# Starting a gMLP phase with three tiles in flight while the weights arrive

**Profiler page.** The page is one execution under the profiler, slowest core; times in us unless marked ns, Lnnn a source line. Parts: engine busy times, 40 slices in busy tenths (PEclk is TensorE's granted clock), DMA queues, the critical chain, the costliest instruction groups (busy, mean ns, idle before and its releaser), DMA issues.

```text
span 3005.1 us, 63535 instructions; the slowest of 8 cores (2996.6 to 3005.1 us)
## 1 busy us (share of the span) xinstructions
PE 2927.6 (97%) x23656; PEld 2096.5 (70%) x23656; DVE 1866.2 (62%) x2725; ACT 1455.5 (48%) x2084; POOL 708.7 (24%) x1023
## 2 busy tenths in 40 slices
PE   5999989999999999998999999999999999999998
PEld 3666667767768768676676666756686786776875
DVE  1554556657657558565666676666585675775764
ACT  3544544535436336352555546565363463553643
POOL 1221123213214123132010101024232332322322
PEclk8999999999999999999999999999999999999999
DMA  9788671110210211374122121259412021021011
GB/s 174 169 175 194 165 177 49 64 71 26 74 67 19 78 43 50 95 159 99 62 74 86 64 87 70 79 118 183 87 57 78 22 71 71 15 85 62 25 57 43
DMA packets 119565, 258.84 MB, mean 86 GB/s; under 512 B 11488, under 2 KB 57824, under 8 KB 119136
## 3 DMA queue, kind: packets, MB, share of 16 engines
q1 hardware_dynamic: 57024, 205.23, 19.7%
q0 software_dynamic: 62240, 49.55, 12.4%
HBM read 237.19 MB, written 67.11 MB: 101 GB/s over the span
## 4 chain that ended last, share of the span: by engine, by line
PE 95%; DMA 2%; ACT 1%; issue 1%; DVE 1%; POOL 0%; ACTq 0%; DVEq 0%; POOLq 0%; SPq 0%
PE ps L669 41%; PE ps L683 20%; PE ps L1084 7%; PE ps L1076 7%; PE ps L353 4%; PE ps L342 4%; PE ps L379 3%; PE ps L1110 3%; PE ps L1144 2%; PE ps L96 2%; DMA big<-a_w_in 1%; ACT big L1203 1%; PE ps L1116 1%; DMA big<-hin 1%; PE ps L367 0%
## 5 line engine op out<-in xcount | busy, mean ns | idle before, releaser
L669 PE MATMUL ps<-big 128*128 128x258 bf16 x11264 | 1244.9, 273 | 3.9 <-DVE big L486 3.8
L669 PEld LDWEIGHTS ps<-big 128*128 128x128 bf16 x11264 | 1095.5, 97 | 154.0 <-issue 4.5
L718 ACT ACTIVATE big<-ps,big 128x512 f32<-128x512 f32 x704 | 545.2, 775 | 693.3 <-PE ps L669 690.0
L840 POOL TENSOR_TENSOR big<-big 128x512 bf16<-128x512 f32 x352 | 448.9, 1276 | 1010.3 <-ACT big L725 1010.3
L683 PE MATMUL ps<-big 128*128 128x512 bf16 x2816 | 615.1, 379 | 0.0
L777 DVE SCALAR_TENSOR_TENSOR big<-ps,big 128x512 f32<-128x512 f32 x704 | 527.0, 749 | 129.2 <-ACT big L718 109.8
L780 DVE SCALAR_TENSOR_TENSOR big<-ps,big 128x512 f32<-128x512 f32 x704 | 528.5, 751 | 75.4 <-DVE big L777 2.7
L683 PEld LDWEIGHTS ps<-big 128*128 128x128 bf16 x2816 | 274.3, 98 | 322.0
L1203 ACT ACTIVATE big<-ps 128x512 bf16<-128x512 f32 (+2 forms) x368 | 289.1, 818 | 293.7 <-PE ps L1110 256.8
L788 DVE TENSOR_TENSOR big<-ps,big 128x1024 f32<-128x1024 f32 x64 | 78.4, 1225 | 446.7 <-PE ps L683 374.4
L142 ACT ACTIVATE big<-big 128x1024 bf16<-128x1024 f32 x192 | 202.0, 1053 | 286.3 <-DVE big L788 275.3
(11 more groups left out here) (70 smaller groups left out, 1848.7 us busy)
## 6 DMA issues: line engine op xcount, KB each, us to landing
big<-hmid SPq DMA_DIRECT2D x192, 512.0 KB, 3.9
hmid<-big SPq DMA_DIRECT2D x96, 512.0 KB, 2.9
big<-hin SPq DMA_DIRECT2D x64, 512.0 KB, 7.1
big<-f_w_in POOLq DMA_DIRECT2D x43, 512.0 KB, 14.0
hout<-big SPq DMA_DIRECT2D x32, 512.0 KB, 2.6
big<-f_w_down POOLq DMA_DIRECT2D x22, 512.0 KB, 37.9
big<-a_w_in POOLq DMA_DIRECT2D x4, 1024.0 KB, 27.7
big<-w_kv POOLq DMA_DIRECT2D x4, 1024.0 KB, 15.2
```

The lines of the kernel that those rows point to most:

```text
L669: ins = e.matmul(out, lhsT=self.up_weight(j, half, k), rhs=self.hnT[:, k, blk * 256:blk * 256 + 258], start=(k == 0), stop=(k == 7))
L718: e.activation(out=self.halves(acc), in_=self.shifted(t, j, half, 2), func=AF.Identity, scale=self.cw[:, f, 2:3], bias=self.cw[:, f, 3:4]) ...
L840: e.tensor_tensor(out=self.gated[:, j, :], in0=self.accG[n % 3], in1=self.accU[n % 3], op=ALU.mult).then_inc(self.s_prod, 1)
```

**Timings so far.**

| what | value |
|---|---|
| time, median of 3 runs | 3007.96 us (3007.04 to 3448.09) |
| profiled execution, its own time | 3006.67 us, span 3005.1 us |
| PE busy | 2927.6 us (97% of the span) |
| DVE, ACT, POOL busy | 62%, 48%, 24% |
| chain that ended last | PE 95%, DMA 2% |
| first of 40 slices (75 us): PE, PE clock | 5 tenths busy, 8 tenths of full clock |
| first loads of `a_w_in`: first U half starts, second U half starts, V starts | 16.82, 31.48, 43.92 us |
| square of 128 rows on ACT (L142), scale (L201), gelu of a 128x1024 unit (L403, L411) | 1.05, 1.10, 1.02 us |
| V normalization (L462), gain copy (L102), on DVE | 1.28, 1.22 us |

**Reference program.**

```python
def gmlp_mixer(h, w_in, v_norm_g, w_s, b_s, w_out):   # h here: rmsnorm(h, a_norm_g)
    z = jax.nn.gelu(h @ w_in)                 # 1024 -> 2048
    u, v = jnp.split(z, 2, axis=-1)
    v = rmsnorm(v, v_norm_g)
    w = jnp.where(mask[None], w_s, 0)         # 8 groups of 128 x 128, block-lower-triangular
    v = v.reshape(B, S // 128, 128, 8, 128)
    s = jnp.einsum('gij,bnjgc->bnigc', w, v) + b_s.T[None, None, :, :, None]
    out = u * s.reshape(B, S, 1024)
    return out @ w_out                        # added to the residual rows by the caller
...
h = h + gmlp_mixer(rmsnorm(h, a_norm_g), ...)
h = h + conv_ffn(rmsnorm(h, f_norm_g[0]), ...)
```

**Change tried.** The work before the loop now makes T and U of tiles 0, 1 and 2, then V of the same three tiles, and T of tile 3. In order on PE: T0, first half of U0, T1, first half of U1, second halves of U0 and U1, T2, U2, V0, V1, the transposes of `w_s`, V2, T3. Tiles 1 and 2 have their own `u`, `vn` and `hnT` places, partly in `ZONE_W` from piece 13 on, and the load of the pieces 12 and 13 at turn 7 waits for the product of turn 5. The turns 0 to 3 are: S0, U3, O0; S1, V3, T4, O1; S2, U4, O2; S3, V4, T5, O3. From turn 4 on the order is the old one. On SP the rows of tiles 1 and 2 are asked for ahead of `gvb` and `bsb`, then the rows of tile 3, and the other small parameters come last. On DVE `hnT` of tile 3 follows both V normalizations of tile 2 and stands ahead of the bias and product of turn 0; on ACT the squares and scales of tile 3 stand between the V work of tiles 1 and 2.

```diff
@@ -119,7 +119,6 @@
         e.tensor_scalar(out=self.ncb, in0=self.cb, scalar1=-1.0, scalar2=None, op0=ALU.mult).then_inc(self.s_scaled, 1)
 
     def sp_params(self, e, w):
-        e.dma_start(out=self.g_a, in_=w["a_gcol"][:, :]).then_inc(self.s_ga, 16)
         for l in range(2):
             e.dma_start(out=self.g_f[l], in_=w["f_gcol%d" % l][:, :]).then_inc(self.s_par, 16)
             e.dma_start(out=self.cw[l].rearrange("p a b -> p (a b)"), in_=w["f_cw%d" % l][:, :]).then_inc(self.s_par, 16)
@@ -243,7 +242,16 @@
 class PhaseA:
 
 
+
+
     NTL = NTOK // 256
+
+    U_IN = {0: 3, 2: 4}
+    V_IN = {1: 3, 3: 4}
+    T_IN = {1: 4}
+    ROWS_IN = {0: 4, 2: 5}
+    U_PLACE = {1: 1, 2: 2, 4: 1}
+    U_BEFORE = {3: 0, 4: 1, 5: 3}
 
     def __init__(self, core, rows, ring, w):
         self.core, self.rows, self.ring, self.w = core, rows, ring, w
@@ -256,9 +264,11 @@
         self.wsT = c.at(ZONE_G + 12288, [8, 128], BF16)
         self.bsb = c.at(ZONE_G + 14336, [8, 128], F32)
         self.Wo_b = c.at(ZONE_G + 18432, [2, 1024], BF16)
-        self.u = c.at(ZONE_G + 22528, [8, 256], F32)
-        self.vn = [c.at(ZONE_G + 30720 + 2048 * i, [1024], BF16) for i in range(2)]
-        self.hnT = c.at(rows.hnT_at, [8, 256], BF16)
+        early = ZONE_W + 13 * 4096
+        self.u = [c.at(at, [8, 256], F32) for at in (ZONE_G + 22528, early, early + 8192)]
+        self.vn = [[c.at(at + 2048 * i, [1024], BF16) for i in range(2)]
+                   for at in (ZONE_G + 30720, early + 16384, early + 20480)]
+        self.hnT = [c.at(at, [8, 256], BF16) for at in (rows.hnT_at, rows.hnT_at + 4096, early + 24576)]
         self.wsb = c.at(ZONE_W + 21 * 4096 + 2048, [8, 128], BF16)
         self.gvb = c.row_gain
         self.vnorm = Power(c, "a_vnorm")
@@ -280,24 +290,67 @@
         self.s_prod = c.sem("a_prod")
         self.s_O = c.sem("a_O")
         self.s_h = c.sem("a_h")
-        ring.use(rows.s_hnT, 2, "T", 0)
-        self.count_uv(0)
+        self.u_done = {}
+        self.count_T(0)
+        self.count_U(0, 0)
+        self.count_T(1)
+        self.count_U(1, 0)
+        self.count_U(0, 1)
+        self.count_U(1, 1)
+        self.count_T(2)
+        self.count_U(2, 0)
+        self.count_U(2, 1)
+        self.count_V(0)
+        self.count_V(1)
         ring.use(self.s_wsT, 1, "wsT")
-        ring.use(rows.s_hnT, 4, "T", 1)
+        self.count_V(2)
+        self.count_T(3)
         for t in range(self.NTL):
             ring.use(self.s_prod, 2 * t + 1, "S", t, 0)
             ring.use(self.s_prod, 2 * t + 2, "S", t, 1)
-            if t + 1 < self.NTL:
-                self.count_uv(t + 1)
-            ring.use(rows.s_hnT, 2 * (t + 2) + 2, "T", t + 2)
+            if self.u_in(t) is not None:
+                self.count_U(self.u_in(t), 0)
+                self.count_U(self.u_in(t), 1)
+            if self.v_in(t) is not None:
+                self.count_V(self.v_in(t))
+            if self.t_in(t) is not None:
+                self.count_T(self.t_in(t))
             ring.use(self.s_h, 2 * t + 1, "O", t, 0)
             ring.use(self.s_h, 2 * t + 2, "O", t, 1)
 
-    def count_uv(self, t):
-        self.ring.use(self.s_u, 2 * t + 1, "U", t, 0)
-        self.ring.use(self.s_u, 2 * t + 2, "U", t, 1)
+    def count_T(self, t):
+        self.ring.use(self.rows.s_hnT, 2 * t + 2, "T", t)
+
+    def count_U(self, t, s):
+
+        done = {(0, 0): 1, (1, 0): 2, (0, 1): 3, (1, 1): 4}
+        self.u_done[t, s] = done.get((t, s), 2 * t + s + 1)
+        self.ring.use(self.s_u, self.u_done[t, s], "U", t, s)
+
+    def count_V(self, t):
         self.ring.use(self.s_v, 2 * t + 1, "V", t, 0)
         self.ring.use(self.s_v, 2 * t + 2, "V", t, 1)
+
+    def u_in(self, t):
+        return self.U_IN.get(t) if t < 4 else t + 1 if t + 1 < self.NTL else None
+
+    def v_in(self, t):
+        return self.V_IN.get(t) if t < 4 else t + 1 if t + 1 < self.NTL else None
+
+    def t_in(self, t):
+        return self.T_IN.get(t) if t < 3 else t + 2
+
+    def rows_in(self, t):
+        return self.ROWS_IN.get(t) if t < 3 else t + 3 if t + 1 < self.NTL else None
+
+    def u_of(self, t):
+        return self.u[self.U_PLACE.get(t, 0)]
+
+    def vn_of(self, t):
+        return self.vn[t if t < 3 else 0]
+
+    def hnT_of(self, t):
+        return self.hnT[2 if t == 2 else t % 2]
 
     def ps(self, *what):
         return self.core.unit(self.ring.unit(*what))
@@ -309,16 +362,28 @@
     def pe(self, e):
         e.wait_ge(self.core.s_ident, 3)
         self.rows.pe_pair(e, self.ring, 0)
-        self.pe_U(e, 0)
+        self.pe_U(e, 0, 0)
+        self.rows.pe_pair(e, self.ring, 1)
+        self.pe_U(e, 1, 0)
+        self.pe_U(e, 0, 1)
+        self.pe_U(e, 1, 1)
+        self.rows.pe_pair(e, self.ring, 2)
+        self.pe_U(e, 2, 0)
+        self.pe_U(e, 2, 1)
         self.pe_V(e, 0)
+        self.pe_V(e, 1)
         self.pe_wsT(e)
-        self.rows.pe_pair(e, self.ring, 1)
+        self.pe_V(e, 2)
+        self.rows.pe_pair(e, self.ring, 3)
         for t in range(self.NTL):
             self.pe_S(e, t)
-            if t + 1 < self.NTL:
-                self.pe_U(e, t + 1)
-                self.pe_V(e, t + 1)
-            self.rows.pe_pair(e, self.ring, t + 2)
+            if self.u_in(t) is not None:
+                self.pe_U(e, self.u_in(t), 0)
+                self.pe_U(e, self.u_in(t), 1)
+            if self.v_in(t) is not None:
+                self.pe_V(e, self.v_in(t))
+            if self.t_in(t) is not None:
+                self.rows.pe_pair(e, self.ring, self.t_in(t))
             self.pe_O(e, t)
 
     def pe_wsT(self, e):
@@ -329,19 +394,18 @@
                               in_=self.wsb[:, g, :], identity=self.core.ident)
         ins.then_inc(self.s_wsT_pe, 1)
 
-    def pe_U(self, e, t):
+    def pe_U(self, e, t, s):
         e.wait_ge(self.rows.s_hnT, 2 * t + 2)
-        for s in range(2):
-            u = self.ring.pe_wait(e, "U", t, s)
-            if t == 0:
-                e.wait_ge(self.s_wu[s], 16)
-            for fl in range(4):
-                f = 4 * s + fl
-                out = self.core.ps[:, u * 1024 + fl * 256: u * 1024 + (fl + 1) * 256]
-                for k in range(8):
-                    ins = e.matmul(out, lhsT=self.Wu[:, k, f * 128:(f + 1) * 128], rhs=self.hnT[:, k, :],
-                                   start=(k == 0), stop=(k == 7))
-            ins.then_inc(self.s_U, 1)
+        u = self.ring.pe_wait(e, "U", t, s)
+        if t == 0:
+            e.wait_ge(self.s_wu[s], 16)
+        for fl in range(4):
+            f = 4 * s + fl
+            out = self.core.ps[:, u * 1024 + fl * 256: u * 1024 + (fl + 1) * 256]
+            for k in range(8):
+                ins = e.matmul(out, lhsT=self.Wu[:, k, f * 128:(f + 1) * 128], rhs=self.hnT_of(t)[:, k, :],
+                               start=(k == 0), stop=(k == 7))
+        ins.then_inc(self.s_U, 1)
 
     def pe_V(self, e, t):
         if t == 0:
@@ -350,7 +414,7 @@
             u = self.ring.pe_wait(e, "V", t, b)
             for half in range(2):
                 for k in range(8):
-                    ins = e.matmul(self.core.bank(2 * u + half), lhsT=self.hnT[:, k, b * 128:(b + 1) * 128],
+                    ins = e.matmul(self.core.bank(2 * u + half), lhsT=self.hnT_of(t)[:, k, b * 128:(b + 1) * 128],
                                    rhs=self.Wv[:, k, half * 512:(half + 1) * 512], start=(k == 0), stop=(k == 7))
             ins.then_inc(self.s_V, 1)
 
@@ -364,7 +428,7 @@
                 g = 4 * s + gl
                 for b in range(2):
                     at = u * 1024 + gl * 256 + b * 128
-                    ins = e.matmul(self.core.ps[:, at:at + 128], lhsT=self.vn[b][:, g * 128:(g + 1) * 128],
+                    ins = e.matmul(self.core.ps[:, at:at + 128], lhsT=self.vn_of(t)[b][:, g * 128:(g + 1) * 128],
                                    rhs=self.wsT[:, g, :], start=True, stop=True)
             ins.then_inc(self.s_S, 1)
 
@@ -383,36 +447,46 @@
 
     def act(self, e):
         self.rows.act_pair(e, 0)
+        self.rows.act_pair(e, 1)
         self.act_u(e, 0, 0)
+        self.act_u(e, 1, 0)
+        self.rows.act_pair(e, 2)
         self.act_u(e, 0, 1)
-        self.rows.act_pair(e, 1)
-        self.act_v(e, 0, 0)
-        self.act_v(e, 0, 1)
-        for t in range(self.NTL):
-            self.rows.act_pair(e, t + 2)
-            if t + 1 < self.NTL:
-                self.act_u(e, t + 1, 0)
-                self.act_u(e, t + 1, 1)
-                self.act_v(e, t + 1, 0)
-                self.act_v(e, t + 1, 1)
+        self.act_u(e, 1, 1)
+        self.act_u(e, 2, 0)
+        self.act_u(e, 2, 1)
+        self.act_v(e, 0)
+        self.act_v(e, 1)
+        self.rows.act_pair(e, 3)
+        self.act_v(e, 2)
+        for t in range(self.NTL):
+            if self.t_in(t) is not None:
+                self.rows.act_pair(e, self.t_in(t))
+            if self.u_in(t) is not None:
+                self.act_u(e, self.u_in(t), 0)
```

(128 more changed lines are left out.)

**Predicted.** PE was taken to bound the kernel, idle early for weights and V's normalization. Old S0 end 62.57 plus 29.6 us of moved work is 92.2, less U3's start near 84: gain 8 to 9 us, 2999 us, range 2990 to 3006.

**Outcome.** The kernel needs nearly the same time, 0.22% less.

The changed kernel took 2999.63 us (median of 10 runs) against 3007.03 us for the kernel before (10 runs). The medians differ by 7.4 us, or 0.2%. The ratio is 0.9978, with a 95% interval of 0.9968 to 0.9989, which is 6.6 us. Some executions of every kernel here were disturbed (a whole die at a lower clock, 3061 us and more); they are left out of all ratios but not of the medians, except for the run with hnT of tile 3 made early.

A forecast was written before the change was run, and what follows sets the result against it.

The forecast's parts named there:

- the main mechanism: Beginning of the kernel: 29.6 us of PE work on later tiles moved into PE's idle time; gain 8 to 9 us.
- V's weights: Beginning: rows of tiles 2 and 3, 2 MB, delay the landing of V's weights 3 to 7 us, to 47 to 51 us.
- the extra rows: Beginning: rows of tiles 2 and 3, 2 MB at 3.4 us for a MB, come ahead of the last weights.
- the U of tile 2: Before the loop: tile 2's rows are asked for only when tile 1's are scaled, so U2 ends near 53 us.
- the U of tile 3: Turn 0: U3 starts near 84 us, about 9.5 us after the last V, which ends about 74.5 us.
- The new wait before the U of tile 3: Turn 0: PE waits about 8 us for hnT of tile 3, in place of the old 5.7 us.
- No wait of note in the short turns: Turns 0 to 3: DVE has just enough time beside 7 us of U or V; no wait of note.

**Why the prediction was right.**

**The size came out, and the main mechanism held.** I had forecast 2999 us, a gain of 8 to 9 us, by PE work moved into time that PE spent idle, and the kernel took 2999.63 us against 3007.03. The main cause of the outcome is this: while the DMA engines bring the first weights, PE now makes U and V of two more tiles from rows that now come ahead of other loads, and it was busy for 40.3 of the first 60 us in place of 25.1. At the first spatial product the kernel had a lead of 17.3 us. The lead is how far PE is ahead of the old kernel when the work done ahead is counted: the product started 12.3 us later (71.9 us in place of 59.6), with 29.6 us of work done ahead. Of this lead 7.6 us were lost before the next spatial product and 5.0 us in turn 3, and about 5 us were left at the end of phase A.

**That gain needs the new order of the row loads.** The new PE order with the old order of the loads took 3008.59 us, ratio 1.0002 (0.9992 to 1.0012), no gain in the total: the rows of tile 1 came 6.9 us later, and the spatial products of turns 0 and 1 started 7.8 us later. It, too, had a lead at the first spatial product, 9.5 us, and lost more than that at the same two places. The order of the loads alone, in the old kernel, gave 3003.84 us, ratio 0.9987, since V's weights landed 2.3 us earlier. I had summed the extra rows only as a burden on the weights. They are also what feeds PE.

**V's weights: the term was too large, and off the path.** I had put their landing 3 to 7 us later, at 47 to 51 us. The longest landing of these loads grew from 32.8 to 34.1 us after an issue near 11 us, so about 1.3 us, and PE waited for none of them. The first V started at 49.6 us (mean) because the U of tile 2 ahead of it was late, which I had forecast too, with its end near 53 us; it ended at 50.5 us. So the U of tile 3 was forecast at 84 us and came at 81.4.

**The new wait before the U of tile 3 was right.** I had forecast about 8 us for hnT of tile 3 (the transposed rows that this U reads), behind ACT and DVE work of tile 2. It was 7.6 us, and the U then took 9.99 us, with the granted clock at 0.50 for its first 6 us, in place of 7.15. With that work moved ahead of the V of tile 2 the same U took 7.15 us, the kernel took 2993.35 us, and its phase A ended 6.9 us sooner. I had set nothing down for the slow U, and that was sound: the old kernel, too, ran its U at this place slowly, in 8.98 us where 6.99 is usual, so the clock is nearly even between the two.

**"No wait of note in the short turns" failed.** I had counted DVE's time beside U and V, and not the round of a store and then a load of residual rows, nor that POOL has nothing to wait for in turn 2. It therefore issued the weights of turns 2 and 3 together, four loads of 512 KB at 109.6 us, just ahead of the store. The store took 8.2 us, the rows behind it came late, PE waited 2.8 us, and the V of tile 4 ran 8.37 us in place of 7.07. The lead fell from 9.7 to 4.7 us. With those weights moved to later turns the kernel took 2995.41 us and the spatial product of turn 4 started 4.7 us sooner.

**The exact size was in part luck.** PE was ready for the U of tile 3 2.6 us earlier than forecast, and 5 us were lost in turn 3 that I had not counted. These two misses cancelled in part. Phase A alone gained 5.0 us and not 8 to 9; the rest of the 7.4 us came behind it, and I had no term for it.

**What stays open.** At the end of phase A the cores are 5.0 us ahead in the mean, and their spans differ by 6.5 us. Of the other 1.5 us, PE's wait at the start of the FFN explains 0.5 (2.6 us before, 2.1 after, means of the cores). The last 1.0 us can be chance: the mean span of the cores went from 2993.1 to 2995.6 us between the changed kernel's executions behind the ratio. The two repairs, hnT of tile 3 made early and the weights moved, were not run together. Nor does a run show what one tile ahead would give in place of two.

**What to carry to other kernels.**

Idle time at the start can be filled by work of later tiles, but the gain is set by what feeds that work: ask when its input rows land, and in which order the queue brings them, before counting engine time. Follow the lead from turn to turn with one table of starts, since what was won (17.3 us here) is given back at the first places where the order of the other engines or a burst of loads was not made for it (7.6 and 5 us). When turns lose a wait, look at the engine that issues loads: here it ran ahead and issued two turns' loads at once.

**What the runs showed that I had not expected.**

In the old kernel two broadcasts of 512 KB put behind the rows of tile 1, and seven small parameter loads put behind those of tile 2, let V's weights land 2.3 us sooner. In the new one the same kind of move brought tile 1's rows 6.9 us sooner, and without it the whole gain was gone. And an idle stretch of 2.8 us ahead of the V of tile 4 cost 1.3 us more by the lower clock (0.50 from 132 to 135 us), one of 7.6 us ahead of the U of tile 3 about 2.8 us.
